# Pair sums before the mean matmuls, stores of x by columns, and another order in the attention steps

### What does this kernel compute?

```python
def block(x, c, ...):
    mod = silu(c) @ w_ada + b_ada                     # 6 x 2048: shifts, scales, gates ("ada")
    h = rms_norm(x, g1) * (1 + sc1) + sh1
    q, k, v, gu, gv = split(h @ w_in)                 # 1024 | 256 | 256 | 1024 | 1024
    q, k = rope(q), rope(k)                           # 16 query heads, 4 key/value heads, of 64
    attn = sink_attention(q, k, v)                    # each query sees 128 keys before it and itself
    u = gelu(gu)
    gvn = rms_norm(gelu(gv), gm_gain)
    gm = u * chunk_spatial_gate(gvn)                  # causal 128x128 per channel group
    x = x + gt1 * (concat(attn, gm) @ w_out)
    h2 = rms_norm(x, g2) * (1 + sc2) + sh2
    y = (silu(causal_conv3(h2 @ w_gate)) * (h2 @ w_up)) @ w_down    # inner width 5632
    return x + gt2 * y

def rms_norm(x, g):
    return x * rsqrt(mean(x * x, axis=-1) + EPS) * g
# after the second layer: y = rms_norm(x, g_final)
```

### What was edited?

The squares of four chunks are written as two pairs in fp32, VectorE adds the two of each pair (`sums`, bf16), and TensorE multiplies two sums instead of four squares. This holds for four of the five norms; the first one of all keeps its code. The store of x at the end of layer 0 is cut by columns: the first two tiles go as soon as they are added, the third when it is, and columns that layer 1 doesn't need are neither stored nor read back. Six ada slabs that were multiplied in the gate stage and beside the output projection are multiplied in attention steps 9 to 14, so that steps 2 to 23 have one each. In an attention step TensorE multiplies gated values first, then attention values, then keys and values; ScalarE takes the results in the same order (gelu first); VectorE rotates queries before keys.

```diff
-ADA_STEPS = list(range(2, 9)) + list(range(15, 24))
+ADA_STEPS = list(range(2, 24))
...
+    sqf = [place("sqf%d" % i, NO + 3136 * i, [128, 2, 392]) for i in range(2)]
+    sums = [place("sums%d" % i, 20672 + 800 * i, [128, 392], BF16) for i in range(2)]
...
# norm_act_square
-        old = prior(nm, n, 2 - c4)
-        if old:
-            act.wait_ge(*at("nrm_mm", old))
-        act.activation(out=sq[c4 % 2][:, :, 0:b - a], in_=x_cols(nm, n, c4), func=AF.Square).then_inc(
-            *up("nrm_sq", (nm, n, c4)))
+        old = prior(nm, n, 1 - c4)
+        for half in range(2):
+            if old[0] == norm_seq[0]:
+                act.wait_ge(*at("nrm_mm", old))
+            else:
+                act.wait_ge(*at("nrm_sum", (*old, half)))
+            act.activation(out=sqf[half][:, :, 0:b - a], in_=x_cols(nm, n, c4)[:, 2 * half:2 * half + 2, :],
+                           func=AF.Square).then_inc(*up("nrm_sq", (nm, n, c4, half)))
+
+    def norm_dve_sum(nm, n, c4):
+
+        w = TILES[nm][n][1] - TILES[nm][n][0]
+        old = prior(nm, n, 1 - c4)
+        if old[0] != norm_seq[0]:
+            dve.wait_ge(*at("nrm_mm", old))
+        for half in range(2):
+            dve.wait_ge(*at("nrm_sq", (nm, n, c4, half)))
+            dve.tensor_tensor(out=sums[half][:, 0:w], in0=sqf[half][:, 0, 0:w], in1=sqf[half][:, 1, 0:w],
+                              op=ALU.add).then_inc(*up("nrm_sum", (nm, n, c4, half)))
...
# norm_pe_mean
-        pe.wait_ge(*at("nrm_sq", (nm, n, c4)))
-        for j in range(4):
-            ins = pe.matmul(bank[7][:, 0:b - a], mean, sq[c4 % 2][:, j, 0:b - a], start=(c4 == 0 and j == 0),
-                            stop=(c4 == 3 and j == 3))
+        for half in range(2):
+            pe.wait_ge(*at("nrm_sum", (nm, n, c4, half)))
+            ins = pe.matmul(bank[7][:, 0:b - a], mean, sums[half][:, 0:b - a], start=(c4 == 0 and half == 0),
+                            stop=(c4 == 3 and half == 1))
...
# attention, TensorE, step t
+                if gv_at(t):
+                    pe_gv(*gv_at(t))
+                if inside(t - 4):
+                    pe_values(*pn(t - 4))
                 if kv_at(t) is not None:
...
                     pe_kv(1, kv_at(t))
-                if inside(t - 4):
-                    pe_values(*pn(t - 4))
-                if gv_at(t):
-                    pe_gv(*gv_at(t))
...
# attention, ScalarE: act_gelu, act_o, act_kv instead of act_kv, act_o, act_gelu
...
# attention, VectorE, step t
+                if inside(t - 1):
+                    dve_q(*pn(t - 1))
                 if kv_at(t) is not None:
                     dve_k(1, kv_at(t))
-                if inside(t - 1):
-                    dve_q(*pn(t - 1))
...
# both last projections, VectorE, step k (nm_next and dve_add in the down projection)
+                    if k and m in (None, 4 * j + 1):
+                        beside_sum(nm2, k - 1)
...
# read back of x for layer 1
-                src = x_keep if l else x_d
-                sp.dma_start(out=xT[:, m:end, :], in_=src[:, m:end, :]).then_inc(*up("x_back%d" % k, l, 16))
+                src = x_keep[:, m:end, xc(o0):XW] if l else x_d[:, m:end, :]
+                sp.dma_start(out=xT[:, m:end, xc(o0):XW] if l else xT[:, m:end, :], in_=src).then_inc(
+                    *up("x_back%d" % k, l, 16))
...
# store of x at the end of layer 0
+                for c4 in range(4):
+                    sp.wait_ge(*at("down_add", (l, 10, 4 * c4 + 3, 1)))
+                    sp.dma_start(out=x_keep[:, 4 * c4:4 * c4 + 4, left:cut],
+                                 in_=xT[:, 4 * c4:4 * c4 + 4, left:cut]).then_inc(*up("x_kept%d" % c4, "left", 16))
...
-                    sp.dma_start(out=x_keep[:, 4 * c4:4 * c4 + 4, :], in_=xT[:, 4 * c4:4 * c4 + 4, :]).then_inc(
-                        *up("x_kept%d" % c4, None, 16))
+                    sp.dma_start(out=x_keep[:, 4 * c4:4 * c4 + 4, cut:right],
+                                 in_=xT[:, 4 * c4:4 * c4 + 4, cut:right]).then_inc(*up("x_kept%d" % c4, None, 16))
```

More of the change, by code:

```diff
@@ L88, in slab_list @@
         out += [("u", l, 1), ("u", l, 2)]
-        out += [("ada", 0, j) for j in (32, 33)] if l == 0 else []
         out += [("u", l, 3)]
-        out += [("ada", 0, j) for j in (34, 35)] if l == 0 else []
         for j in range(4):
             out += [("oa", l, j)]
-            out += [("ada", 0, 36 + j)] if l == 0 else []
+            out += [("ada", 0, 38 + j)] if l == 0 and j < 2 else []
         out += [("og", l, j) for j in range(4)]
@@ L470, in beside_act, with beside_sum @@
                 step(n - 1, c4)
+    def beside_sum(nm, k):
+        norm_dve_sum(nm, k // 4, k % 4)
     def beside_dve(nm, k, step):
@@ L1130, in act_side @@
                     act_kT(1, kv_at(t - 1))
+                if gv_at(t):
+                    act_gelu(*gv_at(t))
+                if inside(t - 4):
+                    act_o(*pn(t - 4))
                 if kv_at(t) is not None:
                     act_kv(1, kv_at(t))
[L1133 to L1136, removed]
                 if kv_at(t - 1) is not None and not ktr_beside(t):
@@ L1472, in pe_side @@
                         pe_gate_unit(l, t, ti)
-                    if l == 0 and t >= 4:
-                        pe_ada(0, 28 + t)
                 if t == AHEAD:
@@ L1483, in beside_a @@
             def beside_a(n):
-                if l == 0 and n % 3 == 2:
-                    pe_ada(0, 36 + n // 3)
+                if l == 0 and n in (2, 5):
+                    pe_ada(0, 38 + n // 3)
             for p in range(2):
@@ L1560, in dve_side @@
             for h in range(8):
-                for t in ((4, 5) if h == 0 else (5 + h,) if h < 3 else ()):
-                    if l == 0:
-                        dve_ada(0, 28 + t)
                 dve_gate(h)
@@ L1575, in dve_side @@
                                ("out_add", (l, "oa", m, ti)))
-                if l == 0 and n % 3 == 2:
-                    dve_ada(0, 36 + n // 3)
+                if l == 0 and n in (2, 5):
+                    dve_ada(0, 38 + n // 3)
             dve_samples(l, 32, ("out_add", (l, "oa", 15, 2)), (l, "oa"))
@@ L1582, in dve_side @@
                 ti, j = divmod(k, 4)
-                for m in range(4 * j, 4 * j + 4) if k < 12 else []:
-                    dve_into_x(l, 32, m, at_bank["og", m, ti], *tiles[ti], ("out_mm", (l, "og", m, ti)),
-                               ("out_add", (l, "og", m, ti)))
+                for m in range(4 * j, 4 * j + 4) if k < 12 else [None]:
+                    if m is not None:
+                        dve_into_x(l, 32, m, at_bank["og", m, ti], *tiles[ti], ("out_mm", (l, "og", m, ti)),
+                                   ("out_add", (l, "og", m, ti)))
+                    if k and m in (None, 4 * j + 1):
+                        beside_sum(nm2, k - 1)
                 if ti == 2:
@@ L1848, in dve_side @@
                 ti, j = divmod(k, 4)
-                for m in range(4 * j, 4 * j + 4) if k < 12 else []:
-                    dve_add(10, m, ti)
+                for m in range(4 * j, 4 * j + 4) if k < 12 else [None]:
+                    if m is not None:
+                        dve_add(10, m, ti)
+                    if k and m in (None, 4 * j + 1):
+                        if k == 1:
+                            dve.wait_ge(*at("keep_out", l))
+                        beside_sum(nm_next, k - 1)
                 if ti == 2:
@@ L1928, in sp_side @@
             else:
+                left, cut, right = xc(LAYER[1]["o0"]), xc(tiles[1][1]), XW
+                for c4 in range(4):
+                    sp.wait_ge(*at("down_add", (l, 10, 4 * c4 + 3, 1)))
+                    sp.dma_start(out=x_keep[:, 4 * c4:4 * c4 + 4, left:cut],
+                                 in_=xT[:, 4 * c4:4 * c4 + 4, left:cut]).then_inc(*up("x_kept%d" % c4, "left", 16))
                 for c4 in range(4):
```

### What did one profiled run look like?

The page is one execution under the profiler, slowest core; times in us unless marked ns, Lnnn a source line. Parts: engine busy times, 40 slices in busy tenths (PEclk is TensorE's granted clock), DMA queues, the critical chain, the costliest instruction groups (busy, mean ns, idle before and its releaser), DMA issues.

```text
span 3143.2 us, 59793 instructions; the slowest of 8 cores (3127.0 to 3143.2 us)
## 1 busy us (share of the span) xinstructions
PE 2945.0 (94%) x22020; PEld 1845.7 (59%) x22076; DVE 1739.3 (55%) x4420; ACT 929.5 (30%) x2013; POOL 149.5 (5%) x285
## 2 busy tenths in 40 slices
PE   2289999999999999999999799899999999999997
PEld 1155556656666666666666454566666666666665
DVE  0558853555555555555544588446455555555546
ACT  3248850251111111111113488405211111111125
POOL 0100000000000000000000000000000000000000
PEclk8599999999999999999999899999999999999999
DMA  9974579576755665657563912464873433444332
GB/s 232 170 130 79 99 145 208 92 128 123 130 109 102 126 119 97 113 105 133 108 121 69 201 30 41 112 150 80 145 133 76 81 73 66 78 81 81 69 55 108
DMA packets 47994, 345.58 MB, mean 110 GB/s; under 512 B 5560, under 2 KB 7896, under 8 KB 10976
## 3 DMA queue, kind: packets, MB, share of 16 engines
q0 software_dynamic: 40208, 286.64, 50.8%
q1 hardware_dynamic: 7504, 55.12, 5.3%
HBM read 608.37 MB, written 22.08 MB: 201 GB/s over the span
## 4 chain that ended last, share of the span: by engine, by line
PE 87%; DMA 7%; DVE 2%; ACT 2%; issue 1%; DVEq 0%; POOL 0%; ACTq 0%; POOLq 0%
PE P L1699 21%; PE P L1711 21%; PE P L1662 17%; PE P L1411 7%; DMA ring<-w_all 7%; PE P L948 4%; PE P L1683 3%; PE P L814 3%; PE P L677 3%; PE P L323 2%; PE P L780 2%; ACT Pr L1029 1%; PE P L387 1%; PE P L896 1%; DVE P L1253 0%
## 5 line engine op out<-in xcount | busy, mean ns | idle before, releaser
L1379 DVE SCALAR_TENSOR_TENSOR xT<-P,modT,xT 128x386 f32<-128x386 f32 (+5 forms) x1152 | 684.8, 596 | 551.9 <-PE P L1662 377.3
L1757 ACT ACTIVATE c<-P,table_s 128x386 f32<-128x386 f32 (+3 forms) x264 | 172.2, 654 | 1172.4 <-PE P L1699 1172.4
L1662 PE MATMUL P<-gT,ring 128*128 128x386 bf16 (+2 forms) x2784 | 488.4, 318 | 0.0
L1699 PE MATMUL P<-hT,ring 128*128 128x388 bf16 (+2 forms) x2928 | 483.0, 320 | 0.0
L1711 PE MATMUL P<-hT,ring 128*128 128x386 bf16 (+2 forms) x2928 | 479.0, 318 | 0.0
L1711 PEld LDWEIGHTS P<-hT,ring 128*128 128x128 bf16 x2928 | 285.5, 97 | 167.7
L1699 PEld LDWEIGHTS P<-hT,ring 128*128 128x128 bf16 x2928 | 284.6, 98 | 166.4 <-issue 1.7
L1662 PEld LDWEIGHTS P<-gT,ring 128*128 128x128 bf16 x2784 | 270.8, 97 | 161.0
L1806 DVE TENSOR_TENSOR gT<-c,P 128x386 bf16<-128x386 f32 (+2 forms) x264 | 141.0, 535 | 372.1 <-PE P L1711 335.5
L294 POOL DMA_DIRECT2D ring<-w_all x212 | 112.4, 531 | 2187.6 <-PE P L1711 1093.7
L1699 PE MATMUL P<-hT,far 128*128 128x388 bf16 (+2 forms) x1296 | 213.5, 318 | 0.0
(11 more groups left out here) (198 smaller groups left out, 3112.4 us busy)
## 6 DMA issues: line engine op xcount, KB each, us to landing
ring<-w_all POOLq DMA_DIRECT2D x212, 1024.0 KB, 12.5
far<-w_all POOLq DMA_DIRECT2D x52, 1024.0 KB, 10.9
xT<-x SPq DMA_DIRECT2D x4, 2320.0 KB, 44.3
x_keep<-xT SPq DMA_DIRECT2D x4, 2320.0 KB, 24.5
away<-w_all POOLq DMA_DIRECT2D x8, 1024.0 KB, 27.1
xT<-x SPq DMA_DIRECT2D x2, 4060.0 KB, 24.8
y<-yb SPq DMA_DIRECT2D x8, 686.0 KB, 3.2
xT<-x_keep SPq DMA_DIRECT2D x1, 4060.0 KB, 14.5
```

The lines of the kernel that those rows point to most:

```text
L1379: ins = dve.scalar_tensor_tensor(out=xT[:, m, xc(a):xc(a) + p], in0=bank[b][:, 0:p], scalar=modT[:, l, gate + m, 0:1], in1=xT[:, m, xc(a): ...
L1662: ins = pe.matmul(bank[b][:, 0:z - a], v[:, k, (m % 8) * 128:(m % 8 + 1) * 128], gT[g % 2][:, k, fw(a):fw(z)], start=(k == 0), stop=(k == 3))
L1699: ins = pe.matmul(bank[b][:, 0:z - a + 2], v[:, k, :], hT[:, k, hc(a) - 2:hc(z)], start=(k == 0), stop=(k == NCH - 1))
L1757: act.activation(out=ring_c(fc, ti)[:, 0:p], in_=bank[b][:, 0:p], func=AF.Identity, bias=tab("cb", l * 44 + fc, l * 44 + fc + 1), scale=ta ...
```

### How long did it take before?

| | before |
|---|---|
| median of 3 runs | 3144.73 us |
| profiled execution | 3144.22 us, span 3143.2 us on the slowest core |
| spans of the cores | 3127.0 to 3143.2 us |
| TensorE (PE) busy | 2945.0 us, 94% |
| VectorE (DVE) busy | 1739.3 us, 55% |
| ScalarE (ACT) busy | 929.5 us, 30% |
| GpSimd (POOL) busy | 149.5 us, 5% |
| mean DMA rate | 110 GB/s |
| DMA share from 250 to 350 us (attention steps of layer 0) | 0.45 |
| DMA share from 430 to 510 us (gate stage of layer 0) | 0.93 |
| DVE busy from 570 to 640 us (last output projection, layer 0) | 38.58 of 70 us |

### What was expected?

TensorE was taken as the bound, running without a gap in the output projection and last down projection, mean matmuls in its queue. -14.9 + 3 - 7 - 4 - 5 = -28 us, so 3117 us, range 3103 to 3132.

### Did it help?

The kernel needs nearly the same time, 0.17% more.

The changed kernel takes 3149.17 us (median of 19 runs), the kernel before 3144.73 us beside it. The ratio is 1.0017, with a 95% interval of 1.0009 to 1.0024: slower by about 5 us, on the edge of no change, where 28 us less were forecast. Some executions show the cores of one die at a lower clock and take longer; they are left out of every ratio here, though not of the medians.

What follows compares the result with a forecast made beforehand.

Steps and rivals of the forecast that it cites:

- the pair sums: Mean matmuls of four norms: 48 groups of four become 48 of two, 14.9 us off TensorE's queue, +3 us against it.
- the order of the steps: Attention steps: gated values no longer wait for a bank, -7 us; queries rotated first, -4 us.
- the ada slabs: Six slabs leave the gate stage's full queue for a half-empty one; -5 us together with the shrinking slab wait before layer 1's queries.
- the cost at a norm's end: Each norm's last group: the sum now follows the square, 0.7 us more each, +3 us in four norms.
- VectorE's load: Sums other than each norm's last lie half a step before their matmuls; VectorE is busy about half of that stretch.
- the gated values' wait on a bank: Layer 1's attention: the 6.0 us wait for a bank that exp still holds goes; with a higher clock after it, -7 us.
- the like wait: Layer 0's attention: the values' 6.1 us bank wait stays, inherited by the gated values because ada matmuls take one bank more.
- the wait for rotated queries: Attention steps: with queries rotated first, some 4 of the 10.6 us that TensorE waits go.
- The slab wait ahead of layer 1's queries: Its 4.6 us shrink with the smaller last store of x; -5 us together with the six moved ada slabs.
- The strongest way to a slower kernel: Late sums or bank releases by VectorE: 48 holds of 0.6 us, +29 us, nothing won in attention, 3159 us; slower 0.02.

### Why was the prediction wrong?

The forecast was 3117 us, 28 us less; measured were about 5 us more (3149.17 us, ratio 1.0017, interval 1.0009 to 1.0024). Three of its terms failed. Of the 33 us between forecast and result, roughly 12 lie in the pair sums (-12 forecast, 0 measured), about 11 in the order of the steps (-11, about 0), and about as much in the ada slabs (a few us of gain forecast, 7.5 us of loss measured). What made the kernel slower than before, and not merely no faster, is the slabs: one of them, stuck in a queue, held TensorE for 10.73 us.

- **The main cause of the missing time: the pair sums, forecast at -15 us with 3 us given back, are worth 0.** With the four squares put back alone the kernel has the same ratio to the kernel before, 1.0017. (A norm's mean over channels is a matmul; the change lets VectorE add squares in pairs first, so TensorE multiplies two sums for each group of four chunks instead of four squares.) The saving per group is real: a pair of mean matmuls takes 0.32 us of TensorE's queue instead of 0.65 us, some 3.9 us in a norm of 12 groups. The step that failed was the cost at a norm's end, put at 0.7 us as if the last sum could follow its square at once; VectorE's load was named only for the other sums, as about half of that stretch. That half was read from 570 to 640 us, which stops before the norm's end; from 644.0 to 653.8 us VectorE was busy 8.83 of 9.80 us in the kernel before already. There two multiplies of the previous tile's norm (3.45 us) stand ahead of the sum before the last, and one more (1.77 us) ahead of the last. The waits became 1.12 + 3.59 us instead of 3.05 us, 1.7 us more and not 0.7 us; over the four norms TensorE waited 19.4 us instead of 12.1. The rest is slower matmuls behind these waits. The last two pairs show 0.80 and 0.95 us instead of 0.49 us. On core 0 the first matmuls after layer 0's projection ran at a granted clock of 0.75 in the mean, a mix of its two levels of 1.2 and 2.4 GHz, and took 7.12 us; before, they had 1.00 and took 5.42 us. After layer 1's projection they take about 6.9 us on all eight cores, against 4.87 us on seven of eight before. Not all of that is the sums' doing: with the four squares put back, layer 0's still took 6.6 to 6.8 us on all cores, layer 1's 4.87 us on seven of eight again. With squares in the last of the three tiles and sums in the first two the kernel took 5.7 us less than the changed one (ratio 0.9999): the saving is given back at the norm's end, not by the sums as such.
- The Trainium skill, in "TensorE: Matmul & The Clock Gate", section "What's actually happening", says that the array's clock is gated by how busy it has lately been. Layer 1's traces agree: after waits of 1.24 and 3.29 us the first 32 matmuls took about 6.9 us, after the old wait of 3.12 us 4.87 us on seven of eight cores. Layer 0's leave it open, as the old wait was followed there by 5.42 us on four cores and by 6.6 to 7.1 us on the other four.
- **The main cause of the loss that turned "no gain" into slower: one slab in a queue.** Six ada slabs moved from the gate stage into attention steps 9 to 14 were forecast at a few us of gain, because the DMA engines are half idle there (share 0.45). Bandwidth was the wrong question. The slab of step 14 stands in GpSimd's queue behind two cache loads that wait for TensorE; it was issued just when it was wanted, and TensorE waited 10.73 us on the slowest core, 9.2 to 10.9 us on the eight. With only those loads moved behind two more slabs the wait was 0.35 us and the kernel some 9 us faster than the changed one (ratio 0.9988 to the kernel before, interval 0.9975 to 1.0001). With the six slabs put back it was 7.5 us faster (0.9993). The step that failed is that the slabs leave a full queue for a half-empty one: I read the share of the engines and not who issues behind what.
- In "Perfetto Trace Analysis", section "Sequencer Loop", the Trainium skill has each sequencer read the next instruction and push it into a queue, and the instruction then wait for its semaphores. This trace shows what such an order means for a DMA queue: the slab, free to go, left at 348.74, right after the loads that had waited 16.98 us.
- **The order of the attention steps**, forecast at -7 us for the gated values' wait on a bank in layer 1 and -4 us for rotated queries. (TensorE multiplies gated values first, then attention values, then keys and values, and VectorE rotates queries before keys.) Both waits went as read, the second further than forecast: the 6.0 us went in layer 1, the like wait stayed in layer 0 (6.1 to 5.7 us), and the wait for rotated queries fell from 10.6 to 1.3 us. What was left out is where keys and values went. Multiplied last, they sit in the bank that the last scores take next, and ScalarE must copy V out first: 15 new waits of 10.0 us in all, beside 2.4 us of new waits for normalised probabilities. With the old order put back alone these 15 waits were gone and the ratio was 1.0015 (0.9997 to 1.0034) against 1.0017, with layer 0's attention 4.9 us shorter and layer 1's attention and gate stage 3.7 us longer. So this term was about 0, or a loss of a few us, and not -11 us.
- **The slab wait ahead of layer 1's queries** was forecast to shrink from 4.6 us with the smaller last store of x. It went: before, seven of eight cores had it, with 0.2 to 4.6 us, and after, no core has one. Layer 1's attention and gate stage together are 7.2 us shorter, 3.5 us of it with the old order as well. That is the one term that came out near its size; no run had the column stores alone.
- The strongest way to a slower kernel was said to be sums that hold TensorE up 0.6 us at each of 48 groups. They held it up 12 times, 19.4 us in all where the squares had held it up 12.1 us, and all at the ends of norms. This rival named the right engine and the wrong place, and the slab in the queue was in no rival.

### What carries over to other kernels?

A load moved into a stretch with idle DMA engines is free only if its queue is free too: look at what the issuing engine waits for just ahead of it, and whether the wait ends before the load is needed. Work moved from the bottleneck engine to another costs nothing only where that engine has time at that moment; the mean over a stretch hides the end, where the chain closes, and a mix (the cheap form in the middle, the direct form at the end) kept 5.7 us that the full change gave away. When an operation goes last in a step, ask which buffer of the ring it now holds and who takes that one next.

### What did the runs show that was not expected?

- After an output projection the first 32 matmuls were slow (6.9 to 7.1 us, against 5.42 us in layer 0 and 4.87 us in layer 1 at their best) on all eight cores of the changed kernel in both layers, where before they were slow on four of eight in layer 0 and on one of eight in layer 1, after the same wait on each core.
- With squares put back, the first matmuls after layer 0's projection still took 6.6 to 6.8 us on all cores, though the wait ahead of them was the old 3.06 us; in layer 1 seven of eight took 4.87 us again. The wait alone doesn't set the clock that follows it; what else does stays open.
- Moving two small loads, 128 KB each, by two places in a queue was worth 9 us, at least as much as any part of the change in these runs.
